# Softmax denominators by a full matrix of ones in a bank of their own, scores in three single banks, gate scans one at a time

## The chip, the core and the metric

The kernel runs on one core of a Trainium2 chip. The core has a matrix engine (TensorE, PE in the rows; PEld is its weight load), a vector engine (VectorE, DVE), an activation engine (ScalarE, ACT), GpSimd (POOL), and SyncE (SP), which issues the DMAs here. Matmuls write to PSUM, which has eight banks of 2 KB per partition, 512 float32 columns each; the others read from there. Each engine issues its own instructions in order, and the engines wait for each other by semaphores. The metric is the device time of one execution in microseconds.

## The reference, cut to what matters

One encoder layer runs on two batches, 512 and 1,024 tokens of width 1,024. The changed part is the attention branch, 8 query heads on 2 key heads of 64, and beside it the gates' scans of the mLSTM branch:

```python
def block(qblk):
    s = jnp.einsum('bkgqd,bksd->bkgqs', qblk, k).astype(jnp.float32)
    p = jax.nn.softmax(s, axis=-1).astype(v.dtype)
    return jnp.einsum('bkgqs,bksd->bkgqd', p, v)
```

The mLSTM needs, for each direction, running sums of the log forget gates and running maxima of the input gates minus those sums (`jnp.cumsum(fc)`, and the maximum inside `mt`). Norms, a projection of 5,904 columns before, and the merge, output projection and convolutional MLP behind are untouched.

## The kernel before, in words

All arithmetic is float32 quality, by splitting each operand into a high part (`_hi`, a rounded type that PE multiplies fast) and the remainder (`_lo`), and adding three products (`mm3`, lines 75 to 79). The stages follow each other: norm and QKV, attention, mLSTM, merge, output projection, MLP, final norm. `attention` (line 525) is the stage of the change.

It treats 24 units in turn: one query head by one chunk of 512 queries. A unit of the short batch has 512 keys, one of the long batch 1,024; a step is 256 keys, so units have two or four steps, 80 in all (`STEPS`; `FIRST[u]` is a unit's first step). The order of work is written out by hand: each engine runs `for i in slots()`, 84 slots (four of lead), and in slot i issues what is due. The projection of 16 further column tiles (`fill`, `project`) is spread over the slots as PE's filler, 4 or 5 units of three matmuls each.

For unit u, transposed scores (keys on partitions) are needed with the row maximum already taken off. So first the pieces (line 938) compute the same scores with queries on partitions into the bank `pM`, one piece of 512 keys at a time, and DVE reduces each to its maximum (799, 801) before the next may overwrite the bank; `top` (810) takes the larger of the two halves of a long unit; four transposes turn the maxima (944), and ACT puts them into a row of `q_max` (739). Then per step: `scores` (955, 956) into one half of `pS`, two banks; ACT takes the exponential (728) and its high part (734); DVE the low part (814); POOL adds the exponentials up (716, 719); PE weighs the values (970, 971) into `pO`.

At a unit's end DVE folds and splits the sum of exponentials (819 to 825). PE reduces it over partitions with two columns of ones, eight matmuls of 2 columns (979, 980), in `pM`, at the end of the unit's last slot, behind its pieces. DVE inverts the 128 x 4 result (835), widens it to 128 x 512 (839), PE turns it (986), again in `pM`, and DVE multiplies the output with it (847).

In DVE's slots 10, 12, ... 20 stand six parts of the gates' work (`gate_scans`); two of them are four scans each in a row (852, 855).

Of the kernel before, what the change touches and what calls it, by code (L numbers as in the profile page):

```python
# [30 lines left out]
P = 128  # L31
# [493 lines left out]
def attention(nc, k):  # L525

    with ExitStack() as ctx:
# [35 lines left out]
        ones = sb("att_ones", [P, 2], F32R)  # L563
# [6 lines left out]
        rinv, rwide, wide_ones = sb("att_rinv", [P, 4]), sb("att_rwide", [P, 4, P]), sb("att_wide1", [P, 4, P])  # L570
# [18 lines left out]
        summed, inverted, widened = sem("p_summed"), sem("inverted"), sem("r_widened")  # L589
        r_turned, normed = sem("r_turned"), sem("o_normed")  # L590
# [26 lines left out]

        halves = ((0, 0, 8), (1, 8, NT))

        @block.sync  # L620
        def _(sp):
            def load_q(u):
                g, c, h = UNITS[u]
                b = u % 3
                if u >= 3:
                    sp.wait_ge(scored, FIRST[u - 2])
# [42 lines left out]
            for i in slots():  # L669
# [3 lines left out]
                if i == seg1:  # L673
                    sp.wait_ge(scored, seg1)
                    load_k(1, 0)
                    sp.wait_ge(weighed, seg1)
                    load_v(1, 0)
                if i == half_way - 1:
                    sp.wait_ge(scored, half_way)
                    load_k(1, 1)  # L680
# [3 lines left out]
                for u in ending(i - 1):  # L684
                    store_a(u)
# [7 lines left out]
                if i == 26:  # L693
                    sp.wait_ge(g_dve, 6)
                    for d in range(2):
                        sp.dma_start(k.negA[d * MH:(d + 1) * MH, :], gf[32 * d:32 * d + MH, :]).then_inc(scans_out, 16)
# [9 lines left out]
        def _(pool):  # L706
# [4 lines left out]
            for i, (u, s) in enumerate(STEPS):  # L711
                pool.wait_ge(exped, i + 1)
# [9 lines left out]
        def _(act):  # L722
            def exp(i):
                act.wait_ge(scored, i + 1)
                if i >= 2:
                    act.wait_ge(lo_done, i - 1)
                    act.wait_ge(added_up, i - 1)
                act.activation(probs[:, i % 2, :], pS[:, i % 2, :, :].rearrange("p a n -> p (a n)"), ACT.Exp).then_inc(exped, 1)  # L728

            def keep_hi(i):  # L730
                act.wait_ge(exped, i + 1)
                if i >= 3:
                    act.wait_ge(weighed, i - 2)
                act.activation(p_hi[:, i % 3, :], probs[:, i % 2, :], ACT.Copy).then_inc(hi_done, 1)  # L734

            def keep_top(u):
                act.wait_ge(m_turned, u + 1)
                act.wait_ge(q_in[u % 3], 48 * (u // 3 + 1))
                act.activation(q_m[H2:H2 + 1, u % 3, :], pM[H2:H2 + 1, :], ACT.Copy).then_inc(m_kept, 1)
# [42 lines left out]
            for bank, n0, n1 in halves:  # L782
                for d in range(2):
                    act.activation(k.floor[:, d, n0:n1, :],
                                   pS[:, 1, bank, 0:(n1 - n0) * R].rearrange("p (t r) -> p t r", r=R)[:, :, 32 * d:32 * d + MH],
# [4 lines left out]
        def _(dve):  # L790
# [42 lines left out]
            def invert(u):  # L833
                dve.wait_ge(summed, u + 1)
                dve.reciprocal(rinv[:, :], pM[:, 0:8].rearrange("p (q e) -> p q e", e=2)[:, :, 0]).then_inc(inverted, 1)
                dve.wait_ge(inverted, u + 1)
                if u:
                    dve.wait_ge(r_turned, u)
                dve.tensor_tensor(rwide[:, :, :], wide_ones[:, :, :], rinv[:, :].unsqueeze(2).to_broadcast([P, 4, P]),
                                  ALU.mult).then_inc(widened, 1)  # L840

            def normalise(u):
                dve.wait_ge(r_turned, u + 1)
# [3 lines left out]
                dve.tensor_tensor(o_out[:, u % 2, :], o_sum[:, :], pM[0:H2, :], ALU.mult).then_inc(normed, 1)  # L847

            def scans(out_t, data1, op1):
                segs = ((0, SEG_TILES[0] * P), (SEG_TILES[0] * P, TOK))  # L850
                for s0, s1 in segs:
                    dve.tensor_tensor_scan(out_t[0:32, s0:s1], g_ones[0:32, 0:s1 - s0], data1[0:32, s0:s1], 0.0,
                                           ALU.mult, op1)
                    rev = slice(s1 - 1, s0 - 1 if s0 else None, -1)
                    last = dve.tensor_tensor_scan(out_t[32:64, rev], g_ones[32:64, 0:s1 - s0], data1[32:64, rev],
                                                  0.0, ALU.mult, op1)
                last.then_inc(g_dve, 1)

            def gate_scans(n):
# [4 lines left out]
                elif n == 1:  # L864
                    dve.wait_ge(g_dve, 1)
                    scans(t1, gf, ALU.add)
                elif n == 2:
                    dve.wait_ge(g_dve, 2)
                    dve.tensor_tensor(gi[:, :], gi[:, :], t1[:, :], ALU.subtract).then_inc(g_dve, 1)
                elif n == 3:  # L870
                    dve.wait_ge(g_dve, 3)
                    scans(t0, gi, ALU.max)
                elif n == 4:
                    dve.wait_ge(g_dve, 4)
                    dve.tensor_scalar(gf[:, :], t0[:, :], -1.0, None, ALU.mult).then_inc(g_dve, 1)
                elif n == 5:
                    dve.wait_ge(g_dve, 5)
                    dve.tensor_tensor(t0[:, :], gf[:, :], t1[:, :], ALU.subtract).then_inc(g_dve, 1)
# [5 lines left out]
            dve.memset(wide_ones[:, :, :], 1.0).then_inc(fixed_v, 1)  # L884
            dve.wait_ge(fixed_v, 3)
            for g in range(2):
                fill.low(dve, g)
            for i in slots():
                for u in ending(i - 1):
                    invert(u)  # L890
                if i + 1 >= 0 and i + 1 < NS:
                    keep_lo(i + 1)
                for u in ending(i - 1):
# [12 lines left out]
                if i >= 10 and i % 2 == 0:  # L906
                    gate_scans((i - 10) // 2)
# [3 lines left out]
            for bank, n0, n1 in halves:  # L911
                for d in range(2):
                    last = dve.tensor_copy(k.a_col[:, d, n0:n1, :],
                                           pS[:, 0, bank, 0:(n1 - n0) * R].rearrange("p (t r) -> p t r", r=R)[:, :, 32 * d:32 * d + MH])
# [4 lines left out]
        def _(pe):  # L919
# [21 lines left out]
            def turn_top(u):  # L941
                pe.wait_ge(topped, u + 1)
                for qb in range(4):
                    last = pe.transpose(pM[:, qb * P:(qb + 1) * P], tops[:, qb, :], k.ident[:, :])
                last.then_inc(m_turned, 1)

            def scores(i):
# [3 lines left out]
                if i >= 2:  # L951
                    pe.wait_ge(exped, i - 1)
                for a, kt in enumerate(keys(u, step)):
                    cols = slice(kt * P, (kt + 1) * P)
                    pe.matmul(pS[:, i % 2, a, :], k_st[:, cols], q_st[:, u % 3, :], start=True, stop=False)
                    last = pe.matmul(pS[:, i % 2, a, :], k_m[0:H2 + 1, cols], q_m[0:H2 + 1, u % 3, :],  # L956
                                     start=False, stop=True)
                last.then_inc(scored, 1)
# [24 lines left out]
            def turn_inverse(u):  # L983
                pe.wait_ge(widened, u + 1)
                for qb in range(4):
                    last = pe.transpose(pM[:, qb * P:(qb + 1) * P], rwide[:, qb, :], k.ident[:, :])
                last.then_inc(r_turned, 1)

            def turn_gates(src, half, done_at):
                for bank, n0, n1 in halves:  # L990
                    for t in range(n0, n1):
                        last = pe.transpose(pS[:, half, bank, (t - n0) * R:(t - n0 + 1) * R], src[:, t * P:(t + 1) * P],
# [4 lines left out]
            pe.wait_ge(fixed_v, 3)  # L997
            tops_done = 0
            ended = 0
            for i in slots():  # L1000
                due = DUE[i + LEAD]
                project(due - 2 * (due // 3))
                for u in ending(i - 1):
# [12 lines left out]
                if PIECES[i + LEAD]:  # L1016
                    if ended:
                        pe.wait_ge(normed, ended)
                    if tops_done:
                        pe.wait_ge(m_kept, tops_done)  # L1020
# [6 lines left out]
                for u in ending(i):  # L1027
                    pe.wait_ge(reduced, pieces_until(i + 1))
                    if ended:
                        pe.wait_ge(normed, ended)  # L1030
                    if tops_done:
                        pe.wait_ge(m_kept, tops_done)
                    sums(u)
            turn_inverse(NU - 1)
            pe.wait_ge(exped, NS)
            pe.wait_ge(g_dve, 6)
            turn_gates(gi, 0, 1)
            turn_gates(t0, 1, 2)
# [1371 lines left out]
```

## Time and profile before

| | |
|---|---|
| median of 3 runs | 2877.07 us (2876.94 to 2881.79) |
| profiled execution | 2880.77 us, its span 2879.0 us |
| PE busy | 2530.7 us (88%), 11,264 matmuls |
| DVE busy | 1723.3 us (60%) |
| ACT busy | 878.9 us (31%) |
| POOL busy | 499.2 us (17%) |
| the 80 exponentials (line 728) | 82.0 us busy, 1025 ns each |
| POOL's additions (line 719) | 139.2 us busy, 2485 ns each |

Busy shares are over the whole span. Idle time of an engine that nobody waits for costs nothing, and a busy PE may still run at the lower of its two clocks, which the granted clock of a stretch tells. Attention takes 196 to 877 us.

### The profile page before, as it was taken

What the parts mean: (1) busy time and instruction counts of PE and PEld (TensorE: products, weight loads), DVE (VectorE), ACT (ScalarE), POOL (GpSimd) and SP (SyncE); (2) the same over time, 40 slices, a digit from 0 to 9 for tenths busy, and PEclk for the clock granted to TensorE, in tenths of its full rate; (3) what the DMA queues carried; (4) which work ended last, traced back from release to release, by engine and by line L of the source; (5) the groups of instructions that cost most, each with busy time, mean ns of one, the idle gap of its engine ahead of it and who ended that gap; (6) DMA issues with size and microseconds to landing.
All of it is one profiled execution on the core that took longest, in us unless ns stands there. A gap on an engine that the chain in (4) does not pass through costs nothing. (4 is left out here: it accounts for less than half of the span.)

```text
span 2879.0 us, 33464 instructions
## 1 busy us (share of the span) xinstructions
PE 2530.7 (88%) x11264; PEld 2057.4 (71%) x11264; DVE 1723.3 (60%) x2333; ACT 878.9 (31%) x1315; POOL 499.2 (17%) x430
## 2 busy tenths in 40 slices
PE   5947879879896999999397997999999999999993
PEld 4835656656674878877286785888888888888882
DVE  4524676656664666765533653766666665657577
ACT  2313534434443544554510232121211111111113
POOL 1521222212232444544221000000000000000000
PEclk9968889989997999999598998999999999999996
DMA  6773224323326353532444432010101110111004
GB/s 186 202 197 97 81 59 141 98 68 108 84 63 204 111 181 109 172 85 70 146 161 148 158 124 59 23 44 22 36 29 36 29 36 29 36 29 36 29 15 182
DMA packets 286226, 268.24 MB, mean 93 GB/s; under 512 B 21672, under 2 KB 228776, under 8 KB 286128
## 3 DMA queue, kind: packets, MB, share of 16 engines
q1 hardware_dynamic: 281376, 253.18, 29.5%
q10 hardware_dynamic: 4752, 13.83, 1.2%
q8 instruction: 52, 0.85, 0.1%
q14 instruction: 46, 0.38, 0.0%
HBM read 197.70 MB, written 69.26 MB: 93 GB/s over the span
## 5 line engine op out<-in xcount | busy, mean ns | idle before, releaser
L2094 DVE TENSOR_TENSOR y_sum<-y_sum,pVal 128x512 f32<-128x512 f32 x252 | 171.6, 688 | 207.3 <-PE pVal L79 207.3
L77 PE MATMUL pG<-h2T_hi,wg_hi 128*128 128x512 f32 x528 | 206.3, 391 | 11.2 <-DVE wg_lo L2041 11.2
L79 PE MATMUL pG<-h2T_lo,wg_hi 128*128 128x512 f32 x528 | 206.1, 390 | 0.0
L78 PE MATMUL pG<-h2T_hi,wg_lo 128*128 128x512 f32 x528 | 206.1, 390 | 0.0
L77 PE MATMUL pVal<-h2T_hi,wv_hi 128*128 128x512 f32 x528 | 205.4, 389 | 0.0
L78 PE MATMUL pVal<-h2T_hi,wv_lo 128*128 128x512 f32 x528 | 205.4, 389 | 0.0
L79 PE MATMUL pVal<-h2T_lo,wv_hi 128*128 128x512 f32 x528 | 205.4, 389 | 0.0
L719 POOL TENSOR_TENSOR p_sum<-p_sum,probs 128x1024 f32<-128x1024 f32 x56 | 139.2, 2485 | 316.1 <-ACT probs L728 316.1
L1223 POOL TENSOR_TENSOR w_sum<-w_sum,w_all 128x512 f32<-128x512 f32 (+3 forms) x128 | 149.6, 1168 | 244.6 <-DVE w_all L1328 222.9
L77 PE MATMUL pZ_a<-hT_hi_a,win_hi_a 128*128 128x512 f32 x384 | 166.3, 433 | 20.3 <-DVE win_lo_a L497 19.9
L2139 ACT ACT_TABLE_LOAD x22 | 28.2, 1283 | 477.1 <-DVE conv L2074 477.1
L2094 DVE TENSOR_TENSOR y_sum<-y_sum,pD 128x512 f32<-128x512 f32 x252 | 172.4, 688 | 0.1
L77 PE MATMUL pZ_m<-hT_hi_m,win_hi_m 128*128 128x512 f32 x384 | 159.9, 416 | 6.5 <-DVE win_lo_m L497 6.4
L728 ACT ACTIVATE probs<-pS 128x1024 f32<-128x1024 f32 x80 | 82.0, 1025 | 271.9 <-PE pS L956 269.2
L78 PE MATMUL pZ_a<-hT_hi_a,win_lo_a 128*128 128x512 f32 x384 | 162.8, 424 | 0.0
L79 PE MATMUL pZ_a<-hT_lo_a,win_hi_a 128*128 128x512 f32 x384 | 162.6, 423 | 0.0
L78 PE MATMUL pZ_m<-hT_hi_m,win_lo_m 128*128 128x512 f32 x384 | 154.7, 403 | 0.0
L79 PE MATMUL pZ_m<-hT_lo_m,win_hi_m 128*128 128x512 f32 x384 | 154.6, 403 | 0.0
L814 DVE TENSOR_TENSOR p_lo<-probs,p_hi 128x1024 fp32r<-128x1024 f32 x80 | 113.1, 1413 | 68.9 <-ACT p_hi L734 68.9
L801 DVE TENSOR_REDUCE att_top<-pM 128x1 f32<-128x512 f32 x128 | 88.4, 690 | 100.2 <-PE pM L938 100.0
L938 PE MATMUL pM<-k_stack,q_stack 128*128 128x512 f32 x160 | 76.5, 478 | 81.6 <-DVE att_top L801 47.3
L497 DVE TENSOR_TENSOR win_lo_m<-win_raw_m,win_hi_m 128x1024 fp32r<-128x1024 f32 x48 | 67.5, 1407 | 97.5 <-ACT win_hi_m L493 97.5
(264 smaller groups left out, 6330.6 us busy)
## 6 DMA issues: line engine op xcount, KB each, us to landing
win_raw_a<-in_w_in SPq DMA_DIRECT2D x48, 512.0 KB, 4.2
win_raw_m<-in_w_in SPq DMA_DIRECT2D x48, 512.0 KB, 4.2
ffn_raw<-in_w_up SPq DMA_DIRECT2D x44, 512.0 KB, 3.8
zT_scratch<-z_st_a SPq DMA_DIRECT2D x48, 256.0 KB, 4.4
zT_scratch<-z_st_m SPq DMA_DIRECT2D x48, 256.0 KB, 4.4
a_T<-zT_scratch SPq DMA_DIRECT2D x16, 768.0 KB, 9.1
ffn_raw<-in_w_down SPq DMA_DIRECT2D x22, 512.0 KB, 4.4
m_raw<-zT_scratch SPq DMA_DIRECT2D x36, 256.0 KB, 3.2
```

The source lines that it names most:

```text
L77: pe.matmul(out, w_hi, x_hi, start=first, stop=False, **kw)
L78: pe.matmul(out, w_lo, x_hi, start=False, stop=False, **kw)
L79: return pe.matmul(out, w_hi, x_lo, start=False, stop=last, **kw)
L497: dve.tensor_tensor(self.w_lo[:, g % 2], self.raw[:, g % 2], self.w_hi[:, g % 2].bitcast(F32), ALU.subtract).then_inc(self.split, 1)
L719: pool.tensor_tensor(acc[:, u % 2, :], acc[:, u % 2, :], probs[:, i % 2, :], ALU.add).then_inc(added_up, 1)
L728: act.activation(probs[:, i % 2, :], pS[:, i % 2, :, :].rearrange("p a n -> p (a n)"), ACT.Exp).then_inc(exped, 1)
L801: dve.tensor_reduce(top2[:, qb, s:s + 1], pM[:, :], AX_X, ALU.max).then_inc(reduced, 1)
L814: dve.tensor_tensor(p_lo[:, i % 3, :], probs[:, i % 2, :], p_hi[:, i % 3, :].bitcast(F32), ALU.subtract).then_inc(lo_done, 1)
L938: pe.matmul(pM[:, :], q_st[:, u % 3, qb * P:(qb + 1) * P], k_st[:, k0:k0 + CH], start=True, stop=True).then_inc(pieced, 1)
L1223: pool.tensor_tensor(w_sum[:, j % 2, d, cols], w_sum[:, j % 2, d, cols], w_all[:, x % RING, cols], ALU.add).then_inc(added_up, 1)
L2094: dve.tensor_tensor(y_sum[:, t, cols], y_sum[:, t, cols], down_bank(2 * t + h), ALU.add).then_inc(summed, 1)
L2139: act.activation(gelu[:, :], conv[:, :], ACT.Gelu_apprx_tanh, bias=b).then_inc(gelu_done, 1)
```

## The change

Denominators: `ones` becomes 128 x 128, and two matmuls of 512 columns (`sums`) with it as the stationary side give the sum over partitions on every partition, in a new bank `pDen`. The widening, the turn of the inverse and their semaphores go; DVE inverts 64 x 512 straight from the bank and multiplies. The turned maxima move from `pM` to `pDen` too; `pM` holds pieces alone, which no longer wait for the normalised output or for the maxima to be kept. On PE the sums are issued a slot later than before, behind the scores; on DVE inversion and multiplication come a slot later, behind the next low part. `turn_top` waits for `inverted` where it waited for `normed`.

Scores: `pS` is three single banks in rotation; a matmul pair fills one, waits for the exponential of three banks earlier, and ACT takes the exponential in halves of 512 columns. ACT issues `keep_hi` ahead of `keep_top`.

Gate scans: twelve parts, one every second slot from slot 10 on, where there were six.

```diff
-        ones = sb("att_ones", [P, 2], F32R)
+        ones = sb("att_ones", [P, P], F32R)
-        pS = ctx.enter_context(nc.psum_tensor("pS", [P, 2, 2, CH], F32))
+        pS = ctx.enter_context(nc.psum_tensor("pS", [P, 3, CH], F32))
+        pD = ctx.enter_context(nc.psum_tensor("pDen", [P, CH], F32))
...
         def _(act):
             def exp(i):
-                act.wait_ge(scored, i + 1)
                 if i >= 2:
                     act.wait_ge(lo_done, i - 1)
                     act.wait_ge(added_up, i - 1)
-                act.activation(probs[:, i % 2, :], pS[:, i % 2, :, :].rearrange("p a n -> p (a n)"), ACT.Exp).then_inc(exped, 1)
+                for a in range(2):
+                    act.wait_ge(scored, 2 * i + a + 1)
+                    act.activation(probs[:, i % 2, a * CH:(a + 1) * CH], pS[:, (2 * i + a) % 3, :], ACT.Exp).then_inc(exped, 1)
...
+                if i + 1 >= 0 and i + 1 < NS:
+                    keep_hi(i + 1)
                 for u in starting(i + 3):
                     keep_top(u)
-                if i + 1 >= 0 and i + 1 < NS:
-                    keep_hi(i + 1)
...
             def invert(u):
                 dve.wait_ge(summed, u + 1)
-                dve.reciprocal(rinv[:, :], pM[:, 0:8].rearrange("p (q e) -> p q e", e=2)[:, :, 0]).then_inc(inverted, 1)
+                if u:
+                    dve.wait_ge(normed, u)
+                dve.reciprocal(rinv[:, :], pD[0:H2, :]).then_inc(inverted, 1)
+
+            def normalise(u):
                 dve.wait_ge(inverted, u + 1)
...
-                dve.tensor_tensor(o_out[:, u % 2, :], o_sum[:, :], pM[0:H2, :], ALU.mult).then_inc(normed, 1)
...
+                dve.tensor_tensor(o_out[:, u % 2, :], o_sum[:, :], rinv[:, :], ALU.mult).then_inc(normed, 1)
...
             for i in slots():
-                for u in ending(i - 1):
-                    invert(u)
                 if i + 1 >= 0 and i + 1 < NS:
                     keep_lo(i + 1)
-                for u in ending(i - 1):
+                for u in ending(i - 2):
+                    invert(u)
                     normalise(u)
...
-                if i >= 10 and i % 2 == 0:
-                    gate_scans((i - 10) // 2)
+                if i >= SCANS_FROM and (i - SCANS_FROM) % 2 == 0:
+                    gate_scans((i - SCANS_FROM) // 2)
...
+                    cols, j = slice(kt * P, (kt + 1) * P), 2 * i + a
+                    if j >= 3:
+                        pe.wait_ge(exped, j - 2)
...
-                for qb in range(4):
-                    cols = slice(qb * P, (qb + 1) * P)
-                    pe.matmul(pM[:, 2 * qb:2 * qb + 2], s_hi[:, cols], ones[:, :], start=True, stop=False)
-                    last = pe.matmul(pM[:, 2 * qb:2 * qb + 2], s_lo[:, cols], ones[:, :], start=False, stop=True)
-                last.then_inc(summed, 1)
...
+                pe.matmul(pD[:, :], ones[:, :], s_hi[:, :], start=True, stop=False)
+                pe.matmul(pD[:, :], ones[:, :], s_lo[:, :], start=False, stop=True).then_inc(summed, 1)
...
-                for u in ending(i - 1):
-                    turn_inverse(u)
-                    ended += 1
                 for u in starting(i + 3):
-                    if ended:
-                        pe.wait_ge(normed, ended)
+                    if sums_done:
+                        pe.wait_ge(inverted, sums_done)
                     turn_top(u)
                     tops_done += 1
...
+                for u in ending(i - 1):
+                    pe.wait_ge(m_kept, tops_done)
+                    sums(u)
+                    sums_done += 1
```

The order of instructions, at the end of the 18th unit (a long one) and the start of the next. On PE before, from the end of the scores in the unit's last slot:

```order
L956 MATMUL pS<-q_max,k_low 128x512
L938 MATMUL pM<-k_stack,q_stack 128x512
L77 MATMUL pZ_a<-hT_hi_a,win_hi_a 128x512
L78 MATMUL pZ_a<-hT_hi_a,win_lo_a 128x512
L79 MATMUL pZ_a<-hT_lo_a,win_hi_a 128x512
L938 MATMUL pM<-k_stack,q_stack 128x512
L979 MATMUL pM<-att_ones,p_fold_hi 128x2
L980 MATMUL pM<-att_ones,p_fold_lo 128x2
```

and on PE after the change, from the end of the scores one slot later (`pDen` is the new bank, `pZ_a` the filler's):

```order
L956 MATMUL pS<-q_max,k_low 128x512
L976 MATMUL pDen<-p_fold_hi,att_ones 128x512
L977 MATMUL pDen<-p_fold_lo,att_ones 128x512
L938 MATMUL pM<-k_stack,q_stack 128x512
L77 MATMUL pZ_a<-hT_hi_a,win_hi_a 128x512
L78 MATMUL pZ_a<-hT_hi_a,win_lo_a 128x512
L79 MATMUL pZ_a<-hT_lo_a,win_hi_a 128x512
L938 MATMUL pM<-k_stack,q_stack 128x512
```

The sums moved from behind the unit's last piece to the next slot, between its scores and its first piece; three filler units behind these rows stand the four transposes of the maxima (944), before and after the change.

On DVE before, from the reductions of the unit's last slot to those of the next (L801 reduces pieces, L810 joins the two halves' maxima):

```order
L801 TENSOR_REDUCE att_top<-pM 128x1 x2
L831 TENSOR_TENSOR o_sum<-pO,o_half 64x512
L835 RECIPROCAL att_rinv<-pM 128x4
L839 TENSOR_TENSOR att_rwide<-att_wide,att_rinv 128x512
L814 TENSOR_TENSOR p_lo<-probs,p_hi 128x1024
L847 TENSOR_TENSOR o_out<-o_sum,pM 64x512
L497 TENSOR_TENSOR win_lo_a<-win_raw_a,win_hi_a 128x1024
L801 TENSOR_REDUCE att_top<-pM 128x1 x2
L810 TENSOR_TENSOR att_tops<-att_top 128x4
L814 TENSOR_TENSOR p_lo<-probs,p_hi 128x1024
```

and on DVE after the change, from the same place:

```order
L806 TENSOR_REDUCE att_top<-pM 128x1 x2
L836 TENSOR_TENSOR o_sum<-pO,o_half 64x512
L819 TENSOR_TENSOR p_lo<-probs,p_hi 128x1024
L497 TENSOR_TENSOR win_lo_a<-win_raw_a,win_hi_a 128x1024
L806 TENSOR_REDUCE att_top<-pM 128x1 x2
L815 TENSOR_TENSOR att_tops<-att_top 128x4
L819 TENSOR_TENSOR p_lo<-probs,p_hi 128x1024
L842 RECIPROCAL att_rinv<-pDen 64x512
L849 TENSOR_TENSOR o_out<-o_sum,att_rinv 64x512
L806 TENSOR_REDUCE att_top<-pM 128x1 x2
```

The reciprocal moved from ahead of the next low part to behind the one after it, and its shape grew from 128x4 to 64x512.

## Rows read from the trace of the kernel before

**Rows 1.** Windows: length; busy of PE, PEld, DVE, ACT, POOL; granted clock; DMA, GB/s.
```profile
196.00:877.00 681.00, 573.14 (x2354) 435.19 (x2352) 413.55 (x487) 275.11 (x315) 164.16 (x80) 0.90 0.33 93
567.20:574.10 6.90, 6.11 (x20) 4.92 (x21) 3.29 (x5) 0.00 (x0) 0.00 (x0) 0.51 0.13 22
711.40:738.30 26.90, 25.09 (x110) 18.98 (x110) 19.66 (x24) 13.68 (x16) 8.69 (x5) 1.00 0.31 82
```

**Rows 2.** Lines of PE, 196 to 877 us: busy, mean ns, idle before.
```profile
L938 PE MATMUL pM<-k_stack,q_stack 128*128 128x512 f32 x160 | 76.5, 478 | 81.6 <-DVE att_top L801 47.3 <-DVE att_tops L799 29.8
...
L979 PE MATMUL pM<-att_ones,p_fold_hi 128*128 128x2 f32 x96 | 25.9, 284 | 17.7 <-DVE att_top L801 14.1 <-DVE att_tops L799 3.6
```

**Rows 3.** Timeline of one long unit: start us, us, what, [idle before <-releaser].
```profile
711.40 0.27 PE L979 MATMUL pM<-att_ones,p_fold_hi 128*128 128x2 f32 x1 [0.79 <-DVE att_top L801]
...
712.31 0.48 PE L77 MATMUL pZ_a<-hT_hi_a,win_hi_a 128*128 128x512 f32 x1
...
713.79 0.60 PE L986 MATMUL pM<-ident,att_rwide 128*128 128x128 f32 x4
...
714.15 0.48 PE L970 MATMUL pO<-p_hi,v_both 128*128 128x512 f32 x1
...
716.55 0.40 PE L956 MATMUL pS<-q_max,k_low 65*128 65x512 f32 x1
...
716.79 0.39 PE L938 MATMUL pM<-k_stack,q_stack 128*128 128x512 f32 x1
...
718.09 2.40 POOL L719 TENSOR_TENSOR p_sum<-p_sum,probs 128x1024 f32<-128x1024 f32 x1 [5.49 <-ACT probs L728]
...
719.24 1.28 DVE L810 TENSOR_TENSOR att_tops<-att_top 128x4 f32<-128x4 f32 x1
...
720.63 0.42 PEld L944 LDWEIGHTS pM<-ident,att_tops 128*128 128x128 f32 x4 [0.52 <-issue]
...
723.03 1.23 DVE L814 TENSOR_TENSOR p_lo<-probs,p_hi 128x1024 fp32r<-128x1024 f32 x1 [2.51 <-ACT p_hi L734]
```

**Rows 4.** Timeline of units with two steps, and the line L825.
```profile
250.02 0.79 PE L938 MATMUL pM<-k_stack,q_stack 128*128 128x512 f32 x1 [3.95 <-DVE att_tops L799]
...
563.47 2.53 POOL L719 TENSOR_TENSOR p_sum<-p_sum,probs 128x1024 f32<-128x1024 f32 x1 [5.56 <-ACT probs L728]
...
563.82 2.73 DVE L825 TENSOR_TENSOR p_fold_lo<-p_fold,p_fold_hi 128x512 fp32r<-128x512 f32 x1
...
567.21 0.76 PE L938 MATMUL pM<-k_stack,q_stack 128*128 128x512 f32 x1 [3.95 <-DVE att_tops L799]
...
634.73 0.51 PE L938 MATMUL pM<-k_stack,q_stack 128*128 128x512 f32 x1 [3.06 <-DVE att_top L801]
...
L825 DVE TENSOR_TENSOR p_fold_lo<-p_fold,p_fold_hi x24: 691/693/2727, 246.6 to 868.5; 128x512 fp32r<-128x512 f32 x24
```

**Rows 5.** Timeline at the gate scans: one long scan and PE's two waits.
```profile
359.82 2.28 DVE L852 TENSOR_TENSOR_SCAN gate_t<-gate_ones,gate_gf 32x1024 f32<-32x1024 f32 x1
...
368.33 0.80 PE L938 MATMUL pM<-k_stack,q_stack 128*128 128x512 f32 x1 [6.62 <-DVE att_top L801]
...
405.28 0.80 PE L938 MATMUL pM<-k_stack,q_stack 128*128 128x512 f32 x1 [7.69 <-DVE att_top L801]
```

**Rows 6.** Lines of DVE, whole span: small reciprocals, copies from a bank, the widening.
```profile
L835 DVE RECIPROCAL att_rinv<-pM 128x4 f32<-128x4 f32 x24 | 4.4, 182 | 18.8 <-PE pM L980 18.8
...
L1364 DVE RECIPROCAL floor_c<-floor_c 128x8 f32<-128x8 f32 x12 | 2.4, 203 | 0.4
...
L1584 DVE RECIPROCAL m_stat<-m_stat 128x12 f32<-128x12 f32 x4 | 0.9, 228 | 11.2 <-ACT m_stat L1554 11.2
...
L913 DVE COPY a_col<-pS 128x32 f32<-128x32 f32 x2 | 0.3, 186 | 0.2 <-PE pS L992 0.2
...
L913 DVE COPY a_col<-pS 128x16 f32<-128x16 f32 x2 | 0.2, 165 | 0.0
...
L839 DVE TENSOR_TENSOR att_rwide<-att_wide,att_rinv 128x512 f32<-128x512 f32 x24 | 18.1, 756 | 0.8
```

More of the change, by code:

```diff
@@ L846, in normalise, with scan @@
                     dve.wait_ge(a_out[u % 2], 16 * (u // 2))
-                dve.tensor_tensor(o_out[:, u % 2, :], o_sum[:, :], pM[0:H2, :], ALU.mult).then_inc(normed, 1)
-            def scans(out_t, data1, op1):
-                segs = ((0, SEG_TILES[0] * P), (SEG_TILES[0] * P, TOK))
-                for s0, s1 in segs:
+                dve.tensor_tensor(o_out[:, u % 2, :], o_sum[:, :], rinv[:, :], ALU.mult).then_inc(normed, 1)
+            def scan(out_t, data1, op1, n):
+                s0, s1 = ((0, SEG_TILES[0] * P), (SEG_TILES[0] * P, TOK))[n // 2]
+                if n % 2 == 0:
                     dve.tensor_tensor_scan(out_t[0:32, s0:s1], g_ones[0:32, 0:s1 - s0], data1[0:32, s0:s1], 0.0,
-                                           ALU.mult, op1)
+                                           ALU.mult, op1).then_inc(g_dve, 1)
+                else:
                     rev = slice(s1 - 1, s0 - 1 if s0 else None, -1)
-                    last = dve.tensor_tensor_scan(out_t[32:64, rev], g_ones[32:64, 0:s1 - s0], data1[32:64, rev],
-                                                  0.0, ALU.mult, op1)
-                last.then_inc(g_dve, 1)
+                    dve.tensor_tensor_scan(out_t[32:64, rev], g_ones[32:64, 0:s1 - s0], data1[32:64, rev], 0.0,
+                                           ALU.mult, op1).then_inc(g_dve, 1)
             def gate_scans(n):
@@ L863, in gate_scans @@
                                              op0=ALU.min, op1=ALU.subtract).then_inc(g_dve, 1)
-                elif n == 1:
+                elif n < 5:
                     dve.wait_ge(g_dve, 1)
[L866 to L875, printed above, removed]
+                    scan(t1, gf, ALU.add, n - 1)
                 elif n == 5:
                     dve.wait_ge(g_dve, 5)
+                    dve.tensor_tensor(gi[:, :], gi[:, :], t1[:, :], ALU.subtract).then_inc(g_dve, 1)
+                elif n < 10:
+                    dve.wait_ge(g_dve, 6)
+                    scan(t0, gi, ALU.max, n - 6)
+                elif n == 10:
+                    dve.wait_ge(g_dve, 10)
+                    dve.tensor_scalar(gf[:, :], t0[:, :], -1.0, None, ALU.mult).then_inc(g_dve, 1)
+                elif n == 11:
+                    dve.wait_ge(g_dve, 11)
                     dve.tensor_tensor(t0[:, :], gf[:, :], t1[:, :], ALU.subtract).then_inc(g_dve, 1)
@@ L950, in scores @@
                     pe.wait_ge(m_kept, u + 1)
-                if i >= 2:
-                    pe.wait_ge(exped, i - 1)
                 for a, kt in enumerate(keys(u, step)):
[L954 to L958, printed above, removed]
+                    cols, j = slice(kt * P, (kt + 1) * P), 2 * i + a
+                    if j >= 3:
+                        pe.wait_ge(exped, j - 2)
+                    pe.matmul(pS[:, j % 3, :], k_st[:, cols], q_st[:, u % 3, :], start=True, stop=False)
+                    pe.matmul(pS[:, j % 3, :], k_m[0:H2 + 1, cols], q_m[0:H2 + 1, u % 3, :],
+                              start=False, stop=True).then_inc(scored, 1)
             def weigh(i):
@@ L976, in sums, with turn_gates @@
                 pe.wait_ge(fold_split, u + 1)
-                for qb in range(4):
-                    cols = slice(qb * P, (qb + 1) * P)
-                    pe.matmul(pM[:, 2 * qb:2 * qb + 2], s_hi[:, cols], ones[:, :], start=True, stop=False)
-                    last = pe.matmul(pM[:, 2 * qb:2 * qb + 2], s_lo[:, cols], ones[:, :], start=False, stop=True)
-                last.then_inc(summed, 1)
[L983 to L989, printed above, removed]
+                pe.matmul(pD[:, :], ones[:, :], s_hi[:, :], start=True, stop=False)
+                pe.matmul(pD[:, :], ones[:, :], s_lo[:, :], start=False, stop=True).then_inc(summed, 1)
+            def turn_gates(src, banks):
                 for bank, n0, n1 in halves:
                     for t in range(n0, n1):
-                        last = pe.transpose(pS[:, half, bank, (t - n0) * R:(t - n0 + 1) * R], src[:, t * P:(t + 1) * P],
+                        last = pe.transpose(banks[bank][:, (t - n0) * R:(t - n0 + 1) * R], src[:, t * P:(t + 1) * P],
                                             k.ident[0:R, 0:R])
@@ L996, in _ @@
             pe.wait_ge(fixed, 2)
-            pe.wait_ge(fixed_v, 3)
-            tops_done = 0
-            ended = 0
+            pe.wait_ge(fixed_v, 2)
+            tops_done = sums_done = 0
             for i in slots():
@@ L1026, in _ @@
                     piece(u, p)
[L1027 to L1038, printed above, removed]
+            sums(NU - 1)
+            pe.wait_ge(exped, 2 * NS)
+            pe.wait_ge(g_dve, 12)
+            turn_gates(gi, gate_banks[0])
+            turn_gates(t0, gate_banks[1])
     return used
```

45 lines of the change are left out of this document (17 added, 28 removed).

## The prediction

> **What bounds the kernel now.** The page says PE is busy for 88% of the span, so the question is where the changed stage makes PE wait. I read the stretches first: attention runs from about 196 to 877 us, and there PE is busy 573 of 681 us, at a mean clock of 0.90 of full, while DVE is busy 414 us [rows 1]. A mean of 0.90 with two levels (1.2 and 2.4 GHz) means that some 136 us of the stage ran at the lower one. Then the groups of PE's lines: in this stage nearly all of PE's named waits stand before the query-key pieces for the row maxima (81.6 us) and before the sums (17.7 us), and DVE's reductions end them [rows 2]. So DVE is not full, yet its order sets PE's pauses: PE issues in order, and so does DVE. Last I read the timelines of one long unit (512 queries against 1,024 keys, four steps) [rows 3], of the units with two steps [rows 4], and of the gate scans [rows 5].
>
> **PE's work that goes.** Per unit the eight two-column matmuls take 711.40 to 712.31 = 0.91 us, and the four transposes of the inverse 713.79 to 714.15 = 0.36 us. Two 512-column matmuls come in, at 0.24 us each (716.55 to 716.79) [rows 3]. That is 0.91 + 0.36 - 0.48 = 0.79 us less, for 24 units -19 us. The sums also leave the place behind the last piece of a step, where they waited for its reduction: -17.7 us [rows 2]. Their inputs have by then been ready for a step.
>
> **The reciprocal.** Before, DVE inverted 4 numbers per partition (0.18 us); now it inverts 512, for 64 partitions, straight from the bank. The trace has no reciprocal as long, so I bound it. From 8 to 12 elements it grows from 203 to 228 ns, 6.25 ns per element, while copies from a bank grow from 165 to 186 ns between 16 and 32 elements, 1.3 ns per element [rows 6]. With the copy's slope the new one takes 0.18 + 508 x 0.0013 = 0.84 us; with the reciprocal's own, 0.18 + 508 x 0.00625 = 3.36 us. I take 3.36, the row of the same operation, and keep 0.84 as a rival.
>
> The Trainium skill, "VectorE: DVE Perf Modes", section "First, the fixed hardware budget", says that a reciprocal is an iterative divide with a repeat count of 8. At the page's 0.96 GHz I estimate 8.3 ns per element and 4.4 us in all, which would add about 1 us to each of the 20 waits below and 20 us to the sum; the slope of the rows, six of those cycles, speaks for less. The same page's table in the section on the TRN2 errata gives 120 cycles and one per element for any operation that reads a bank: 0.66 us here, close to the lower bound, and the sum would be that of rival A. The slope of the rows speaks against it.
>
> **The new wait.** The maxima are turned in the same bank as the denominators (pDen), and the turn of the next unit's maxima now waits until the reciprocal has read the bank (`inverted`). The sums are issued in the step after a unit ends; the turn follows at the start of the next step, in 20 of the 24 units (the first three come before any sums, and one has no sums in the step before it). On DVE the reciprocal stands behind that next step's p_lo, and this behind the reductions. Queued behind PE's waiting transposes are the weighing matmuls, the scores, the next pieces and all projection units, so the wait is PE's own.
>
> Its size in a long unit, on the times of [rows 3]: the second reduction is done when the maximum of the two halves (L810) starts, 719.24, now 0.48 later, 719.7. L810 took 1.28 us and ended at 720.52, as POOL's addition ended (718.09 + 2.40); exp in halves may free POOL a little sooner, so say 720.3. p_lo, 1.23 us, to 721.5 (its p_hi no longer waits for the turn). Reciprocal, 3.36, to 724.9, and 0.1 to be seen: 725.0. PE came to the turn at 720.63 - 0.52 = 720.11, now 0.48 later, 720.6. It waits 4.4 us where it waited 0.5: 3.9 more. In the short units the L810 operation doesn't exist: 719.7 + 1.23 + 3.36 + 0.1 = 724.4, a wait of 3.8. There are 15 of the first kind and 5 of the second: 58 + 19 = +77 us.
>
> **What the reordering gives back.** In short units p_lo waited for a p_hi that ACT issued behind the turned maxima; its fold then ran into POOL's addition (p_fold_lo took 2.73 us beside it, the median of the 24 is 0.69), and PE waited 3.95 us. There are seven such waits of 3.05 to 4.64 us between 250 and 635 us, 26.4 us in sum [rows 4]. With p_hi issued first the fold starts before POOL. About 0.8 us each, the round trip of a piece, stays: -21 us. The gate scans made PE wait 6.62 and 7.69 us [rows 5]; about 13 of that goes. But of the twelve spread pieces six stand just ahead of the p_lo and the reciprocal that PE waits for (about 10 us in sum, a long scan is 2.28), the others partly behind slack: I take +14 back, net +1. Exp in halves adds a fixed part to 80 exps on an engine that is busy 275 of 681 us [rows 1], and the rotation of three banks asks only for an exp that could start a step earlier: 0 for both, up to +5 if they show. At the end of the stage the reciprocal stands in the chain alone, at most its own 3.4 us more: +2.
>
> **The clock.** Behind the 3.95 us wait at 567 us the stretch 567.2 to 574.1 shows a granted clock of 0.51, 1.2 GHz, while the long unit from 711.4 to 738.3, with waits under 1 us, shows 1.00 [rows 1]. PE does half the work in such 6.9 us, so one costs 3.4. If each of the 20 new waits is followed by one, that is 138 us low; with the start of the stage (20 us) and some 20 us elsewhere 178, against 136 now: 42 more, +21 us. From both sides: -10 (only the old stretches go) to +50 (longer stretches).
>
> **Sum**, against the profiled execution's own 2880.8 us (span 2879.0 and 1.8 around it): -19 - 17.7 + 77 - 21 + 1 + 2 + 21 = +43 us. That execution lies 3.7 above the median of the runs; from the median, 2877.1 + 43 = 2920 us.
>
> **Rivals.**
> A, faster: the reciprocal costs 0.84 us. Then each new wait shrinks by 2.5: 15 x 1.4 + 5 x 1.3 = 27 instead of 77, and no new low stretches; nine old ones go, -31. -19 - 17.7 + 27 - 21 + 1 - 31 = -61, 2816 us. For it: all rows of reciprocals are tiny; against: their slope is steady. 9%.
> B, the clock stays up: the wait is there but the work between is dense. +22, 2899 us. Against it: every wait of that length in the stage is followed by low clock. 15%.
> C, no change: as B, and beside it another 20 us of the pieces' waits go (81.6 us stand there, of which my terms use 34), since DVE no longer idles for p_hi and the turned inverse. 2879 us, 8%.
> D, DVE becomes the bound: its busy time goes from 414 to 414 + 24 x (3.36 - 0.18 - 0.76) = 472 us (the 0.76 is the widening that goes [rows 6]), in a long unit from 19.7 to 22.1 of 26.9; reductions lag for the rest of the unit, waits reach 5.5 us and the low stretches 10. +95, 2972 us. 10%.
> My forecast has 58%.
>
> **Chances and range.** Within 0.2% (6 us) is what a measurement can't tell from no change. Faster: A and a small tail, 0.12. Same: C and a tail of B, 0.10. Slower: 0.78. The likeliest case alone spans 2895 to 2950 (reciprocal 3.1 to 3.5 us, 24 us of clock to either side). The range takes in B, C and most of the way to D: 2868 to 2968; A is left out.
>
> **What would show it.** A row for the reciprocal 64x512 near 3.4 us, x24. PE's turn of the maxima (now into pDen) waiting for that reciprocal some 20 times, 3.5 to 4.5 us each, about 80 us in sum. The sums without a wait. The 3 to 4.6 us waits of pieces between 250 and 635 gone, and the two of 6 to 8 us. A mean clock in attention of 0.87 to 0.90, low behind each turn. Stages after attention as long as before. I am wrong if the reciprocal is under 2 us, or if PE's wait at the turn sums to under 40 us.

## The result, and the profile after

The changed kernel takes 2894.0 us (median of 5 runs, 2891.1 to 2897.6) against 2880.9 for the kernel before on the same chip: a ratio of 1.0047 [1.0034, 1.0061]. It is slower, as forecast, but by 13 us, not 43. The profiled execution took 2891.1 us, 10.3 more than that of before.

The page, its line of busy times and the clock's line:

```profile
span 2889.3 us, 32937 instructions
...
PE 2500.8 (87%) x11024; PEld 2031.4 (70%) x11024; DVE 1772.8 (61%) x2308; ACT 885.4 (31%) x1395; POOL 496.4 (17%) x430
...
PEclk9969889999997999999598998999999999999996
```

PE is busy 30 us less than before (2530.7 us on its page) and DVE 50 us more; the span grew all the same, so PE waits more. The windows (columns as in [rows 1]), the first of before, the others of after:

```profile
192.80:876.10 683.30, 576.16 (x2360) 437.67 (x2360) 413.55 (x487) 274.68 (x311) 164.16 (x80) 0.90 0.34 94
```

```profile
196.00:877.00 681.00, 538.87 (x2062) 405.69 (x2061) 457.26 (x453) 280.14 (x389) 161.33 (x80) 0.90 0.33 92
...
194.20:885.80 691.60, 549.44 (x2119) 414.45 (x2120) 461.51 (x458) 281.33 (x391) 161.33 (x80) 0.90 0.33 93
719.70:724.00 4.30, 0.67 (x6) 0.55 (x6) 4.27 (x3) 0.00 (x0) 0.00 (x0) 1.00 0.00 0
724.50:727.90 3.40, 3.40 (x10) 2.64 (x9) 0.00 (x0) 0.46 (x2) 0.00 (x0) 0.50 0.20 43
758.00:781.00 23.00, 22.11 (x92) 16.92 (x91) 14.57 (x19) 10.61 (x15) 8.21 (x4) 0.99 0.30 86
```

The row of before is its whole attention, counted from the end of the 20 us wait of PE that opens the stage. The first row of after is the stretch of [rows 1], at the same clock of 0.90; the stage isn't over at its end. The second is attention whole: PE is busy 27 us less than before (549.4 against 576.2). It starts 1.4 us later (194.2 against 192.8), takes 8.3 longer and so ends 9.7 later (885.8 against 876.1), nearly all of the 10.3. The third is the new wait in a long unit, the fourth the low clock (1.2 GHz) that begins 1 us behind it, the fifth the dense stretch of the next unit. The lines of after, 196 to 890 us:

```profile
L842 DVE RECIPROCAL att_rinv<-pDen 64x512 f32<-64x512 f32 x24 | 80.2, 3342 | 0.5 <-PE pDen L977 0.5
L938 PE MATMUL pM<-k_stack,q_stack 128*128 128x512 f32 x160 | 74.1, 463 | 49.6 <-DVE att_top L806 29.8 <-DVE att_tops L804 14.5
...
L944 PE MATMUL pDen<-ident,att_tops 128*128 128x128 f32 x96 | 22.7, 380 | 86.3 <-DVE att_rinv L842 86.3
...
L976 PE MATMUL pDen<-p_fold_hi,att_ones 128*128 128x512 f32 x24 | 9.6, 400 | 0.0
```

The reciprocal takes 3.34 us. The turned maxima, now in pDen, wait 86.3 us for it; the pieces' 81.6 us are down to 49.6, and the sums no longer wait [rows 2]. The new wait in its place (timeline, start and duration in us), at the same turn as [rows 3]:

```profile
718.52 0.48 DVE L815 TENSOR_TENSOR att_tops<-att_top 128x4 f32<-128x4 f32 x1
...
718.92 1.21 DVE L819 TENSOR_TENSOR p_lo<-probs,p_hi 128x1024 fp32r<-128x1024 f32 x1
...
720.05 3.34 DVE L842 RECIPROCAL att_rinv<-pDen 64x512 f32<-64x512 f32 x1
...
723.45 0.66 PE L944 MATMUL pDen<-ident,att_tops 128*128 128x128 f32 x4 [3.63 <-DVE att_rinv L842]
```

The maxima are ready at 719.0, but PE turns them at 723.45, when the reciprocal has read the bank. These are the links of the forecast's chain; only L815 is shorter, 0.48 us where the forecast had L810's 1.28.

The ledger of attention below is worked out from the trace by the times at which PE issued: PE's work at full clock, what the same work took more at the low one, and gaps from issue to issue (so the waits are a little larger than in the lines). Where work, low clock and small gaps are told apart is a choice that moves single entries by up to 6 us, their differences by 2 or so. "Low" is the time at 1.2 GHz. All in us.

| | stage | work | more at low clock | pieces wait | sums wait | turn of maxima waits | other waits and gaps | low |
|---|---|---|---|---|---|---|---|---|
| before | 683.3 | 486.3 | 55.9 | 94.0 | 23.9 | 8.1 | 15.1 | 135.6 |
| after | 691.6 | 465.1 | 57.2 | 63.3 | 0 | 86.6 | 19.4 | 137.7 |
| difference | +8.3 | -21.2 | +1.3 | -30.7 | -23.9 | +78.5 | +4.3 | +2.1 |

### The profile page after: what moved, and what is told of

The parts are those of the page before. It is cut to its first block and busy times, and to the rows that moved or that the text cites. A ratio compares the mean times of both kernels' runs of the same rounds, so it can differ in the third digit from the quotient of the medians.

```text
span 2889.3 us, 32937 instructions
## 1 busy us (share of the span) xinstructions
PE 2500.8 (87%) x11024; PEld 2031.4 (70%) x11024; DVE 1772.8 (61%) x2308; ACT 885.4 (31%) x1395; POOL 496.4 (17%) x430
## 5 line engine op out<-in xcount | busy, mean ns | idle before, releaser
L77 PE MATMUL pZ_a<-hT_hi_a,win_hi_a 128*128 128x512 f32 x384 | 159.2, 414 | 25.8 <-DVE win_lo_a L497 23.2
L79 PE MATMUL pZ_a<-hT_lo_a,win_hi_a 128*128 128x512 f32 x384 | 156.8, 408 | 0.0
L733 ACT ACTIVATE probs<-pS 128x512 f32<-128x512 f32 x160 | 87.3, 595 | 176.8 <-PE pS L956 176.7
L819 DVE TENSOR_TENSOR p_lo<-probs,p_hi 128x1024 fp32r<-128x1024 f32 x80 | 120.3, 1504 | 9.8 <-ACT p_hi L739 8.8
L77 PEld LDWEIGHTS pG<-h2T_hi,wg_hi 128*128 128x128 f32 x528 | 99.7, 189 | 32.3 <-DVE wg_lo L2019 11.6
```

Source lines behind the costliest of these rows:

```text
L77: pe.matmul(out, w_hi, x_hi, start=first, stop=False, **kw)
L79: return pe.matmul(out, w_hi, x_lo, start=False, stop=last, **kw)
L733: act.activation(probs[:, i % 2, a * CH:(a + 1) * CH], pS[:, (2 * i + a) % 3, :], ACT.Exp).then_inc(exped, 1)
L819: dve.tensor_tensor(p_lo[:, i % 3, :], probs[:, i % 2, :], p_hi[:, i % 3, :].bitcast(F32), ALU.subtract).then_inc(lo_done, 1)
```

## The experiments

Each ratio is to the kernel before, run beside it on the same chip, with its 95% interval; the count of low time in a stage is from the one profiled execution. The first four start from the changed kernel and ask what the 78 us wait for.

**e1: the turned maxima back in pM,** so that no turn waits for the reciprocal.

```diff
-last = pe.transpose(pD[:, qb * P:(qb + 1) * P], ...)   # behind wait_ge(inverted)
+last = pe.transpose(pM[:, qb * P:(qb + 1) * P], ...)   # sums(u) waits for inverted
```

> The changed kernel, but the maxima are again turned in the pieces' bank pM, so that PE's turn no longer waits for the reciprocal; the denominators keep their bank, the next sums wait for the reciprocal. Theory one (the new wait is the whole cost, and low clock follows long waits): the 86 us of waiting at the turn go, and most of the low stretches behind them (57 us of extra time at the lower clock falls to about 20): near 2775 us. Rival (low clock does not hang on these waits): 2894 - 80 = 2814 us, with the same 136 us of low clock in attention. Rival (DVE becomes the bound): the reciprocal now delays the reductions behind it by 3.3 us, pieces wait some 2 us more in each unit, near 2850 us.

2870.9 us, 0.9962 [0.9950, 0.9974], slower than all three guesses and nearest the third. The turn's wait is gone (0.5 us), yet the pieces' went from 49.6 to 114.8. PE's waits of e1 (total, times, longest), then one unit of its timeline:

```profile
PE pM L938 <- DVE att_top L806: 85.0, 30, 7.2
PE pM L938 <- DVE att_tops L804: 25.8, 5, 12.3
```

```profile
658.98 3.34 DVE L842 RECIPROCAL att_rinv<-pDen 64x512 f32<-64x512 f32 x1
661.03 0.40 PE L938 MATMUL pM<-k_stack,q_stack 128*128 128x512 f32 x1
...
662.36 2.54 DVE L849 TENSOR_TENSOR o_out<-o_sum,att_rinv 64x512 f32<-64x512 f32 x1
664.83 1.21 DVE L497 TENSOR_TENSOR win_lo_a<-win_raw_a,win_hi_a 128x1024 fp32r<-128x1024 f32 x1
665.96 0.67 DVE L806 TENSOR_REDUCE att_top<-pM 128x1 f32<-128x512 f32 x1
...
666.69 0.80 PE L938 MATMUL pM<-k_stack,q_stack 128*128 128x512 f32 x1 [4.58 <-DVE att_top L806]
```

The piece of 661.03 is done by 661.5, and its reduction starts at 665.96: the reciprocal stands ahead of it, and so does the normalising, which takes 2.54 us beside POOL's addition (662.01 to 664.36), and a part of the filler's weights. So the shared bank is one part of the cost, and the place of a 3.34 us instruction in DVE's order another.

**e2: a copy in place of the reciprocal; the division is left out.**

```diff
-dve.reciprocal(rinv[:, :], pD[0:H2, :])
+dve.tensor_copy(rinv[:, :], pD[0:H2, :])
```

> The changed kernel with a plain copy from the bank in place of the reciprocal (the division is left out). The copy should take 0.65 us, 2.7 less, so the wait at the turn falls from 86 to about 33 us. If low clock follows the length of waits, low time in attention falls by half (-28 us of extra): near 2812 us. If it follows their number or something else, it stays: 2894 - 53 = 2841 us.

2809.1 us, 0.9750 [0.9736, 0.9764]. Lines and the window of its whole attention:

```profile
L944 PE MATMUL pDen<-ident,att_tops 128*128 128x128 f32 x96 | 16.3, 295 | 32.5 <-DVE att_rinv L842 32.5
L842 DVE COPY att_rinv<-pDen 64x512 f32<-64x512 f32 x24 | 16.2, 675 | 0.5 <-PE pDen L977 0.5
```

```profile
194.30:801.90 607.60, 522.47 (x2120) 392.86 (x2120) 397.07 (x460) 281.23 (x391) 162.34 (x80) 0.95 0.37 106
```

An instruction shorter by 2.67 us, 24 times (64 us in all), made the kernel 85 us shorter: 54 us of the turn's wait went, the low time fell from 138 to 58 us, and PE's busy time, for the same matmuls, from 549.4 to 522.5.

**e3: the reciprocal twice.**

```diff
+dve.reciprocal(rspare[:, :], pD[0:H2, :])
 dve.reciprocal(rinv[:, :], pD[0:H2, :])
```

> The changed kernel with the reciprocal done twice. DVE's extra 3.34 us stands before 20 turns: +67 us of waiting. Theory of the forecast (each long wait is followed by 6.9 us or more of low clock, and longer waits by longer stretches): low time rises from 136 to 200 us or more, +99 us or more, 2993 us. Rival (the low time per wait is set otherwise, and was about 5.5 us in the changed kernel): +67 to +75, 2961 to 2969 us.

2978.3 us, 1.0335 [1.0320, 1.0350]. Lines, then the window of its attention:

```profile
L945 PE MATMUL pDen<-ident,att_tops 128*128 128x128 f32 x96 | 24.7, 407 | 150.6 <-DVE att_rinv L843 150.6
```

```profile
195.60:966.00 770.40, 558.46 (x2120) 421.15 (x2120) 530.42 (x481) 281.29 (x391) 161.05 (x80) 0.86 0.30 84
```

It lies between the two expectations. The kernel is 84 us slower than the changed one. The wait at the turn grows by 64 us (20 waits by some 3.3), and PE's busy time by 9 (558.5 against 549.4); the rest is spread over smaller waits and what lies outside the stage. Low time goes from 138 to 214, but at the 20 turns 72 us of it lie inside the waits, where the changed kernel has 18. So the longer wait costs its own length, and the clock behind it added little.

**e9: the turn later in the step,** behind the weighing matmuls and projections.

```diff
+if i >= 0: weigh(i)
+project(due // 3)
 for u in starting(i + 3): wait inverted; turn_top(u)
-if i >= 0: weigh(i)
-project(due // 3)
```

> The changed kernel with the turn of the maxima moved behind the weighing and one projection unit, just ahead of the scores: PE has 1.6 us more to do before it waits. If the wait is purely PE arriving early, 20 x 1.6 = 32 us go: 2862 us. If the maxima or the projections come late in turn (ACT keeps the maxima right before the next step's scores), part of it comes back: 2875 us or more. Low time: the waits stay over 2.5 us, so the theory that low clock follows long waits says it stays near 136 us.

2874.0 us, 0.9975 [0.9962, 0.9987].

```profile
PE pDen L944 <- DVE att_rinv L842: 51.1, 18, 4.9
PE pM L938 <- DVE att_top L806: 42.6, 25, 6.7
```

35 us of the turn's wait are covered by work of PE, and 15 come back at the pieces (64.5 in the lines against 49.6), as the second expectation had it.

The next four start from the kernel before and do one part of the change each.

**e4: only ACT's order,** the high part of the probabilities ahead of the kept maxima.

```diff
+if 0 <= i + 1 < NS: keep_hi(i + 1)
 for u in starting(i + 3): keep_top(u)
-if 0 <= i + 1 < NS: keep_hi(i + 1)
```

> The kernel before with ACT issuing the high part ahead of the kept maxima, nothing else. Theory: the seven waits of 3 to 4.6 us in short units came from the low part that was late; they go, -21 us, and with them 48 us of low clock, -24: near 2840 us. Rival (the fold meets POOL's addition anyway): waits stay, 2881 us.

2837.8 us, 0.9863 [0.9843, 0.9883]: two swapped lines are worth 40 us, as expected. PE's waits and the window of attention:

```profile
PE pM L938 <- DVE att_top L801: 30.8, 25, 7.8
...
PE pM L938 <- DVE att_tops L799: 15.3, 4, 12.0
```

```profile
196.10:825.50 629.40, 552.14 (x2360) 419.14 (x2360) 410.32 (x487) 276.20 (x311) 159.50 (x80) 0.94 0.36 102
```

The pieces wait 31 us less, and the mean clock rises from 0.90 to 0.94: the low time falls from 136 to 73, and PE's busy time, for the same matmuls, by 24 us (576.2 to 552.1). The profiled execution was the fastest of the four, 8 us under their median, so its gain is a little larger than the usual one.

**e12: the old sums 128 columns wide** instead of 2, with a matrix of ones; nothing else.

```diff
-ones = sb("att_ones", [P, 2], F32R)      # pe.matmul(pM[:, 2 * qb:2 * qb + 2], ...
+ones = sb("att_ones", [P, P], F32R)      # pe.matmul(pM[:, cols], ...
```

> The kernel before, with its eight matmuls of the sums 128 columns wide instead of 2 (each result stands 128 times). A matmul of 128 columns is issued at the same pace as one of 2 (0.11 us), so PE's schedule stays. Theory: in the kernel before, some ten stretches of low clock of 3.4 us begin 1 to 3 us behind the wait and the narrow matmuls of the sums, and none of their kind stand in the changed kernel; with wide matmuls they go, low time in attention falls from 136 us by 20 to 35, the time by 10 to 17 us, to about 2868 us. Rival (the wait ahead of the sums is what lowers the clock): the same 2881 us.

2874.4 us, 0.9984 [0.9975, 0.9993]: some 5 us, where 10 to 17 were expected. The same unit's sums and what follows them, before and then e12:

```profile
452.00:454.60 2.60, 1.86 (x12) 1.72 (x13) 2.01 (x4) 2.02 (x3) 1.94 (x1) 1.00 0.96 268
454.60:458.00 3.40, 3.40 (x12) 2.75 (x11) 2.64 (x4) 0.00 (x0) 0.00 (x0) 0.50 1.05 398
```

```profile
450.40:453.00 2.60, 1.87 (x12) 1.74 (x13) 1.95 (x4) 2.01 (x3) 1.94 (x1) 1.00 0.98 264
453.00:456.40 3.40, 3.40 (x18) 2.81 (x18) 3.04 (x4) 0.00 (x0) 0.00 (x0) 1.00 1.05 399
```

Work, waits and PE's busy time up to 454.6 and 453.0 are alike; in this unit the clock falls behind the two-column matmuls and not behind the 128-column ones. Before has nine such low stretches of 3.4 us behind sums, e12 three. Other traces lean the same way: of the 24 units, with two columns, nine have such a stretch in e5, seven in e7 and five in e4; with 128 columns three in e14. In all the low time falls from 136 to 112. Behind the start of the stage both kernels have the same nine waits of 3 us and more ahead of pieces, so the waits don't explain the difference. But a low stretch doesn't follow every unit's sums in either kernel.

**e5: only the gate scans in twelve parts. e7: only the three score banks and the exp in halves.**

```diff
 # e5, from the kernel before
-scans(...): a run of whole gates at i = 10, 12, ...
+one part at each of i = 10, 12, ..., 32
 # e7, from the kernel before
-pS [P, 2, 2, CH], one exp of 1,024 columns a step
+pS [P, 3, CH], two exps of 512
```

> The kernel before with the gate scans spread over twelve slots as in the change, nothing else. Theory: the two waits of 6.6 and 7.7 us and the 17 us of low clock behind them go, and the single scans (2.3 us at most) mostly fit: -13 - 8 + 8, about 2868 us. Rival (DVE's scans delay the pieces wherever they stand): 2881 us.

> The kernel before with scores in three single banks and the exponentials in halves, nothing else. My term for it was 0, up to +5 us: 2881 to 2886. Rival (a first half begun half a step earlier lets the high part and POOL start earlier): 2870 us.

e5: 2877.1 us, 0.9986 [0.9971, 1.0001]; e7: 2880.3 us, 0.9996 [0.9983, 1.0010]. Neither can be told from nothing, as expected of e7 but not of e5 (2868 us), though in e5 the pieces' waits fall by 7 us.

The last four look for the best version.

**e19: e1 with the whole reciprocal behind the reductions** of its step, and **e10: e1 with the reciprocal in two halves of 256 columns,** one a step, also behind them.

```diff
 # DVE, each step (e10; e19 has one invert(u) for ending(i - 2))
-for u in ending(i - 2): invert(u); normalise(u)
 for u in ending(i): fold(u)
 ... reductions of the pieces, top(u)
+for u in ending(i - 1): invert(u, 0)
+for u in ending(i - 2): invert(u, 1); normalise(u)
```

> The run with the maxima turned in the pieces' bank, and the whole reciprocal moved behind the reductions of the same slot. It tells place from size: if the place makes the gain of the run in halves, this is near it, 2825 us; if 3.34 us in one piece is too long anywhere in DVE's slot, the pieces of the next slot wait for it instead, and it is near 2860 us.

> As the run with the maxima turned in the pieces' bank, but the reciprocal is done in two halves of 256 columns (about 1.7 us each), each at the end of DVE's slot, behind the reductions, one slot apart. Theory: there the 86 us of waits had moved to the pieces (94 us before the change, 125 us there), because the whole reciprocal stood ahead of the reductions; with halves behind them the pieces' waits fall to 60 us or less, no wait is over 3 us but those at the start, and with the long waits the low stretches go as in the run with a copy (58 us low): 2871 - 65 - 30 = 2776 us, at most 2810. Rival (DVE is simply too full): the waits stay over 100 us and the time near 2860 us.

e19: 2836.2 us, 0.9838 [0.9819, 0.9857]. e10: 2817.5 us, 0.9787 [0.9774, 0.9800], the fastest of these kernels but for e2, and 8 us above the most that was expected of it. Lines of e19, then of e10:

```profile
L938 PE MATMUL pM<-k_stack,q_stack 128*128 128x512 f32 x160 | 75.1, 469 | 68.9 <-DVE att_top L806 46.4 <-DVE att_tops L804 18.6
L969 PE MATMUL pO<-p_hi,v_both 128*128 128x512 f32 x160 | 70.5, 441 | 25.3 <-DVE o_sum L836 24.7
```

```profile
L843 DVE RECIPROCAL att_rinv<-pDen 64x256 f32<-64x256 f32 x47 | 81.8, 1741 | 2.3 <-PE pDen L981 1.6 <-DVE att_tops L804 0.6
L942 PE MATMUL pM<-k_stack,q_stack 128*128 128x512 f32 x160 | 75.2, 470 | 69.3 <-DVE att_top L806 49.9 <-DVE att_tops L804 15.9
L973 PE MATMUL pO<-p_hi,v_both 128*128 128x512 f32 x160 | 67.2, 420 | 9.2 <-DVE o_sum L836 8.6
```

The place alone takes the pieces' waits from e1's 114.8 to 68.9; whole, the reciprocal then delays DVE's o_sum and so the weighing (25.3), which halving brings to 9.2. DVE's busy time for it is the same as in after (80.2 and 81.8 us).

**e16: e10 with the scans in other steps** (10, 14, ... 34, 50, ... 66), and **e14: the kernel before with e4, e12 and e16's scans,** so all the gains that need no new denominators.

```diff
-if i >= SCANS_FROM and (i - SCANS_FROM) % 2 == 0: ...
+if i in SCAN_SLOTS: gate_scans(SCAN_SLOTS.index(i))
```

> The run with the reciprocal in two halves, and the twelve gate parts each in the third slot of a long unit, where neither a half of the reciprocal nor the fold stands. There three waits of 4.3 to 5.3 us at 365 to 407 us lie where scans and halves follow each other. If they are due to that, 11 to 14 us of waiting and about 10 us of low clock's cost go: 2817 - 18 = 2799 us. If the scans delay pieces wherever they stand: 2815 us.

> The kernel before with the parts that cost nothing: ACT's high part first, the sums 128 columns wide, gate parts in the third slots; the old denominators (4 numbers per partition, widened and turned) stay. The high part alone gave 2838; wide sums -6, scans -15 (two waits of 7 to 8 us and 17 us of low clock): 2817 us if the parts add up. If the new denominators are worth having once the reciprocal is out of the way, this stays above the run with the reciprocal in halves and gate parts in third slots by some 15 us.

e16: 2822.9 us, 0.9803 [0.9787, 0.9819], no gain over e10, where 18 us were expected. e14: 2840.8 us, 0.9852 [0.9833, 0.9871], no better than e4 alone, where 2817 was expected. e14 has the wider sums and the other scan slots at once, so no run shows which of them keeps e12's 5 us from adding to e4's 40. e16 and e14 have the same scan slots: between them the new denominators, with scores in three banks, are worth some 14 us once the reciprocal is out of the way (against e10 it would be 19).

## Why the prediction was right in its sign and wrong in its size

**The reciprocal: right.** Forecast 3.36 us, measured 3.34, or 6.2 ns for each element beyond the four of before. The slope of the small reciprocals in [rows 6] held over forty times their length; the copy's slope, rival A, didn't. The copy of e2 took 675 ns, 1.0 ns for each element beyond the 32 of [rows 6], a little under that slope. The Trainium skill, "VectorE: DVE Perf Modes", section "First, the fixed hardware budget", gives a repeat count of 8, from which I had estimated 4.4 us; the trace shows 3.34. From its table in the section on the TRN2 errata, 120 cycles and one per element for a read of a bank, I had estimated 0.66 us, which agrees with the copy (0.675) and not with the reciprocal.

**The new wait: right in kind and number, and in size partly by luck.** Forecast 20 waits and +77 us; measured 20 and +78.5. But they range from 1.8 to 6.5 us where I had 3.5 to 4.5, and in six of them a part of the gate scans stands in the chain, 10.5 us in sum (here the wait of 6.49 us):

```profile
377.84 2.27 DVE L854 TENSOR_TENSOR_SCAN gate_t<-gate_ones,gate_gf 32x1024 f32<-32x1024 f32 x1
...
384.55 1.12 PE L944 MATMUL pDen<-ident,att_tops 128*128 128x128 f32 x4 [6.49 <-DVE att_rinv L842]
```

I had counted these 10 under the scans ("about 10 us in sum"), as part of +14. Where the waits stand, then, the forecast was 77 + 10 = 87 against 78.5. So it was 9 too large there, mostly because L815 took 0.48 us and not 1.28: in six of the seven long units behind the scans the wait was 3.6 to 4.3 us, not 4.4.

**PE's work:** -19 against -21.2. **The sums:** -17.7 against -23.9 from issue to issue, -17.7 in the lines. Right.

**The pieces' waits: right in sum, not in its parts.** My terms there were -21 for ACT's order, -13 for the scans and +4 for the scan parts that don't stand ahead of a turn, -30 in all; measured -30.7. But e4 shows that ACT's order alone is worth 31 of them, and e5 gives the scans 7 of 94. In the changed kernel some came back: three waits of 5.1 to 6.7 us. The first, on DVE:

```profile
295.04 3.34 DVE L842 RECIPROCAL att_rinv<-pDen 64x512 f32<-64x512 f32 x1
298.41 0.69 DVE L849 TENSOR_TENSOR o_out<-o_sum,att_rinv 64x512 f32<-64x512 f32 x1
299.02 2.83 DVE L824 TENSOR_TENSOR p_fold<-p_sum 128x512 f32<-128x512 f32 x1
```

The reciprocal pushed the fold, 0.68 us in the median unit, into POOL's addition, where it took 2.83.

**The clock: this step failed.** I wrote: "178, against 136 now: 42 more, +21 us". Measured: 137.7 against 135.6, and PE's work took about as long by it as before (+1.3). Of the 33 us between the forecast's +43 and the profiled execution's +10.3 it is 20; the turn's wait is 9, the sums (from issue to issue) 6, PE's work 2, and small waits before the projections and the weighing, with what lies outside the stage, take some 4 back.

The 178 were 138 behind the 20 new waits, 20 at the start and 20 elsewhere. The trace has 96, 22 and 20, so the one member that was wrong is the first; with 96 in its place the term is about 0. I took 6.9 us low behind each wait from one stretch, 567.2 to 574.1 [rows 1]; behind the 20 new waits there are 12 stretches of 3.4 us and 8 of 6.8. And a low stretch doesn't cost half its length where PE waits in it: 18 of the 96 us lie inside the waits.

What went was sized right, but not for a reason that I gave. Before, the 136 us are 23 at the start, 72 behind the nine long waits of the pieces (3 to 7.7 us), 31 behind nine of the sums, and 10 elsewhere. I had looked for the low clock behind waits only, and not behind the two-column matmuls, which the change also removes (e12). After, they are 22 at the start, 96 at the turns and 20 at three long waits of the pieces. That is why the mean clock of attention reads 0.90 in both kernels: old low stretches were exchanged for new ones.

Rival B ("the clock stays up", 2899) comes nearest in its number, but that is luck: behind every turn the clock does fall, and only the sum over the stage stays. D is refuted: the pieces waited less, not more. Why some of the stretches are 3.4 us and some 6.8 stays open. The trace shows that in after the eight of 6.8 all begin 0.9 to 3.0 us before PE starts again, and the twelve of 3.4 from 0.7 before to 1.0 behind. The wait's length alone doesn't part them: one of 3.64 us has 6.8, one of 4.74 has 3.4. No run tests it.

## What to carry to other kernels

Before a bank is shared or an instruction made long, list who stands behind it in its own engine's order: here the same reciprocal cost PE 78 us of waits at a shared bank, 65 more at the pieces when it stood ahead of the reductions that PE needs (e1), and some 29 at the pieces and the weighing behind them in halves (e10). Look for the stretches at low clock and for what stands just ahead of each, short matmuls as well as waits: a change can remove as many as it brings, and a mean clock doesn't show it. Add up a forecast by the place where each wait stands, too: two of mine were wrong by 9 and 10 us and hid each other. And try the small parts of a change alone: two swapped lines on ACT were worth 40 us, and the change as a whole hid them.

## What the runs showed of the hardware

- A reciprocal on DVE, 64x512 from a bank, takes 3.34 us; a copy of the same shape 0.675; two of 64x256 1.74 each.
- Eight two-column matmuls behind a wait of 0.8 to 1.2 us were followed by 3.4 us at 1.2 GHz in nine units of the kernel before (nine in e5, seven in e7, five in e4), eight of 128 columns in three of e12 and three of e14, though one takes as long as the other (0.11 us from issue to issue).
- Low clock costs what work it meets: from 138 us (after) to 58 (e2), PE's busy time for the same matmuls fell by 27 us; to 214 (e3), it grew by 9, with 72 us of the low clock at the turns inside waits against 18.
- DVE operations of 0.68 to 0.69 us took 2.5 to 2.8 beside POOL's addition (p_fold above, p_fold_lo in [rows 4], the normalising in e1).
